# The norm's mean first, and modulation rows between feature tiles, in the opening of a diffusion step

**Profile.** How to read it: one execution, slowest core, us unless ns; L and a number is a source line. 1 busy time by engine, 2 the same in 40 slices (tenths; PEclk the granted TensorE clock), 3 DMA queues, 4 the chain that set the end, 5 groups by cost and what they waited for, 6 DMA issues and landing times. The chain is left out here.

```text
span 2985.8 us, 40338 instructions
## 1 busy us (share of the span) xinstructions
PE 2770.3 (93%) x16562; PEld 2645.8 (89%) x16562; DVE 1298.1 (43%) x2121; ACT 817.6 (27%) x1277; POOL 768.3 (26%) x341
## 2 busy tenths in 40 slices
PE   5995888899999999999899996888999999999997
PEld 4994777899999999999899995448999999999996
DVE  5765886673222222222545444554422222222225
ACT  4211666251111111111532222442511111111113
POOL 1553122442111111111322212324321111111112
PEclk9997999899999999999999997998999999999999
DMA  6433100512111111110224335205021111111101
GB/s 239 141 130 86 22 8 1 219 57 87 41 43 41 42 42 42 42 42 32 108 90 161 135 125 202 101 29 219 8 81 42 40 42 42 41 42 42 42 14 64
DMA packets 57436, 226.08 MB, mean 76 GB/s; under 512 B 7344, under 2 KB 17264, under 8 KB 46832
## 3 DMA queue, kind: packets, MB, share of 16 engines
q1 hardware_dynamic: 55744, 224.07, 21.0%
q10 hardware_dynamic: 1584, 0.51, 0.1%
HBM read 190.47 MB, written 29.88 MB: 74 GB/s over the span
## 5 line engine op out<-in xcount | busy, mean ns | idle before, releaser
L216 PE MATMUL ps<-hh,wi_hi 128*128 128x384 f32 x2112 | 707.9, 335 | 0.0
L217 PE MATMUL ps<-hl,wi_hi 128*128 128x384 f32 x2112 | 705.8, 334 | 0.0
L218 PE MATMUL ps<-hh,wi_lo 128*128 128x384 f32 x2112 | 705.8, 334 | 0.0
L1047 DVE TENSOR_TENSOR hid<-ps,hid 128x384 f32<-128x384 f32 x132 | 73.6, 558 | 989.5 <-ACT hid L771 989.5
L216 PEld LDWEIGHTS ps<-hh,wi_hi 128*128 128x128 f32 x2112 | 396.9, 188 | 1.0 <-issue 0.3
L217 PEld LDWEIGHTS ps<-hl,wi_hi 128*128 128x128 f32 x2112 | 396.7, 188 | 1.0 <-issue 0.3
L218 PEld LDWEIGHTS ps<-hh,wi_lo 128*128 128x128 f32 x2112 | 396.7, 188 | 0.0
L771 ACT ACTIVATE hid<-ps 128x384 f32<-128x384 f32 x132 | 65.0, 492 | 1127.9 <-PE ps L218 1127.9
L897 POOL TENSOR_TENSOR wi_lo<-raw_in,wi_hi 128x2048 fp32r<-128x2048 f32 x44 | 203.0, 4614 | 645.5 <-ACT wi_hi L761 645.4
L1058 DVE SCALAR_TENSOR_TENSOR x<-ps,mod,x 128x128 f32<-128x128 f32 (+1 forms) x704 | 327.1, 512 | 76.9 <-PE ps L218 72.7
L216 PE MATMUL ps<-hid_hi,wo_hi 128*128 128x384 f32 x1056 | 354.0, 335 | 2.8 <-DVE x L1058 2.7
(11 more groups left out here) (245 smaller groups left out, 4338.0 us busy)
## 6 DMA issues: line engine op xcount, KB each, us to landing
raw_in<-in_w_ffn_in_dram SPq DMA_DIRECT2D x44, 1024.0 KB, 4.8
wmt<-in_w_mod_t_dram SPq DMA_DIRECT2D x56, 512.0 KB, 3.5
raw_out<-in_w_ffn_out_dram SPq DMA_DIRECT2D x22, 1024.0 KB, 4.8
gla_spill<-turn SPq DMA_DIRECT2D x24, 576.0 KB, 2.8
oraw<-in_w_in_odd_dram SPq DMA_DIRECT2D x24, 512.0 KB, 4.6
wmt_odd<-in_w_mod_t_dram SPq DMA_DIRECT2D x24, 512.0 KB, 5.9
x<-in_x_dram SPq DMA_DIRECT2D x8, 1152.0 KB, 10.5
wm<-in_w_mod_dram SPq DMA_DIRECT2D x16, 512.0 KB, 11.2
```

The lines of the kernel that those rows point to most:

```text
L216: pe.matmul(acc, w_hi, in_hi, start=first, stop=False)
L217: pe.matmul(acc, w_hi, in_lo, start=False, stop=False)
L218: return pe.matmul(acc, w_lo, in_hi, start=False, stop=last)
L1047: dve.tensor_tensor(hid[:, t], ps[:, 2 * t + 1, 0:CW], hid[:, t], ALU.mult).then_inc(hid_done, 1)
```

**Timings so far.**

| | us |
|---|---|
| median of 3 runs | 2981.57 |
| lowest, highest | 2981.26, 2990.1 |
| profiled execution, its own time | 2987.68 |
| profiled execution, span | 2985.8 |
| TensorE busy (share of the span) | 2770.3 (93%) |

**Reference program.**

```python
m = split(silu(cvec) @ w_mod[l] + b_mod[l], 6)      # for context (c_ctx) and latent (c) tokens
h = rmsnorm(x, norm1_g[l]) * (1 + m[1]) + m[0]      # x: 1152 tokens x 1024 features
q, k, v, u = split(h @ w_in_even)                   # 1024 -> 2048
# attention and pooling, output projection, SwiGLU; then an odd layer (gated linear attention)
```

**Patch.** TensorE's order of calls: the mean's matmuls come ahead of row products 0. Row and column products of groups 0 and 1 then come before the first feature tile. Row products of group g + 2 come behind feature tile 2g, and its column products behind feature tile 2g + 1. The other engines' programs are the same.

```diff
-                modulation_rows(0)
                 pe.wait_ge(cleared, 3)
                 pe.wait_ge(summed, KT)
                 for c in range(NC):
                     mm = pe.matmul(ps[:, c, 0:CW], ones[:], stat[:, cs[c]], start=True, stop=True)
                 mm.then_inc(averaged, 1)
-                modulation_columns(0)
+                for g in range(2):
+                    modulation_rows(g)
+                    modulation_columns(g)
                 for g in range(GROUPS):
-                    if g + 1 < GROUPS:
-                        modulation_rows(g + 1)
-                        modulation_columns(g + 1)
                     first_pair(2 * g)
+                    if g + 2 < GROUPS:
+                        modulation_rows(g + 2)
                     first_pair(2 * g + 1)
+                    if g + 2 < GROUPS:
+                        modulation_columns(g + 2)
```

**Estimate beforehand.** The opening was taken as an unsaturated ring of TensorE, VectorE and ScalarE, with TensorE busy nearly all the time from the second weight pair until attention. TensorE's 0.98 + 2.4 = 3.4 us, with VectorE's earlier end, made 4.2: 2981.6 - 4.2 = 2977.4 us, range 2974 to 2981.

**After the run.** The kernel needs nearly the same time, 0.14% less.

| | before | changed |
|---|---|---|
| median of 20 runs each, us | 2985.97 | 2982.24 |
| lowest to highest, us | 2981.13 to 2990.1 | 2974.98 to 2984.95 |
| profiled execution, its own time / span, us | 2987.68 / 2985.8 | 2982.32 / 2980.4 |

The ratio is 0.9986, 95% interval 0.998 to 0.9993: 4.2 us faster, by the interval 2 to 6 us (the medians themselves lie 3.7 us apart). The effect that was forecast was 4.2 us; the time forecast for the kernel, 2977.4 us with a range to 2981, was missed, because the kernel before now has a median 4.4 us above the one that the forecast started from.

What follows compares the result with a forecast made beforehand.

Steps and rivals of the forecast that it cites:

- VectorE gains more than TensorE: Opening: VectorE, idle 6.57 and 3.72 us for rows, ends its last low part near 64.5 instead of 68.87.
- Start, seams and tail: Opening: 0.98 us from the earlier mean, 2.4 from waits before feature tiles 2 and 4, 0.8 before the second weight pair.
- The strongest way to slower: Opening: row products 2 still at the low clock, group 2's weights late; loses some 3 us, 2984.5 us; slower by over 0.3%: 0.02.

**Why the change came out near its forecast size and the time did not.**

Some terms: the opening ends, for this purpose, where TensorE starts its second weight pair, the first work behind all that the change reorders. Feature tiles are numbered from 0, groups of two tiles from 0 as well. A seam is the place where TensorE makes the modulation rows and columns of the next group between two feature tiles. The tail is ScalarE's Exp for lambda and its SiLU, which stand ahead of its first evictions from PSUM.

What decided the measured outcome: the opening got 5.33 us shorter in the traces, and 4.56 us of that comes with the row products of groups 2 and 3 moved between feature tiles, shown by a run with that part alone, which started the second weight pair at 71.11 us where the kernel before did at 75.67 and the changed one at 70.34. The time of the whole kernel came to 0.9986, or 4.2 us less, with an interval of 2 to 6 us in which 5.3 lies. That the absolute time was missed has one cause ahead of all others: the kernel before takes 2985.97 us over 20 runs, and the forecast started from 2981.6.

The steps in turn:

- *TensorE is unsaturated in the opening and nearly saturated from the second pair to attention, so the gain is kept to the end.* Right up to attention: the lead was 5.33 us at the second pair and 5.36 at the start of attention. Behind that it is borne out by the time alone, 4.2 us with 2 to 6. The lead of 5.4 us at the end of the span can't be held for it, as it lay between 3.1 and 8.8 us on the way, and other pairs of traces don't keep theirs: with only the mean moved first a lead of 0.65 us at the second pair was 4.1 us at the end, and the unchanged program, traced again, went from 0.43 us ahead to 2.7 behind. That 5.33 and 5.4 agree is luck.
- *With the mean's matmuls ahead of row products 0, the 0.98 us for which ScalarE's Ln waited are saved.* Right at the place: Ln began at 27.16 instead of 28.12 without a wait. Tile 0 began 0.78 us earlier, since the low granted clock now also fell on column products 1 (1.87 us, at 0.50, for 1.17). With this part alone tile 0 began 1.00 us earlier, 0.34 us of which went on tiles 0 to 3 at the low clock; the second pair gained 0.65 us, only 0.22 against a second trace of the kernel before, and the time shows nothing (1.0004, 0.9994 to 1.0013).
- *At each of two seams TensorE's wait of 0.81 us for VectorE's copy of the rows and that of 0.40 us for the low part go, 2.4 us in all.* The waits went, all four; the term was too small, at 3.05 us measured. What was left of a seam is 2.67 us (1.86 and 0.81, start to start), not the 2.98 us of the two durations added: with work ready on both sides the next piece starts 0.06 us before the end of the row products and 0.14 before that of the columns, and the columns took 0.95 us for 1.05.
- *VectorE gains more than TensorE, and that counts because lambda and the SiLU behind its last low part hold the first eviction and with it TensorE.* Right in kind, and this was the part most open to doubt; too small in size. VectorE's last low part ended 5.3 us earlier, at 63.55 instead of 68.87 (forecast 64.5). In the kernel before, with the Exp and SiLU put behind the evictions, TensorE went from tile 4 to the second pair without a break, in 12.76 us for 14.50: the tail did hold it. The change cut that stretch to 13.35, so 1.15 us for the 0.8 that the forecast had; TensorE's wait at its end went from 1.57 us to 0.62.
- *The sum: the second pair starts 4.2 us earlier.* It started 5.33 us earlier, or 4.90 against the second trace of the kernel before. Start, seams and tail, with 0.98, 2.4 and 0.8 us forecast, measured 0.78, 3.05 and 1.15, and 0.35 us came from tiles 0 to 3, for which nothing was forecast, as more of the low clock fell on column products 1 and less on them. That the timed 4.2 us equals the forecast to the digit is luck, as its interval is 2 to 6.
- *The strongest way to slower, row products 2 at the low clock and late weights for group 2, some 3 us.* Neither happened: those products took 1.92 us at a granted clock of 1.00, and TensorE had no wait for the weights of groups 2 and 3.
- *2981.6 - 4.2 = 2977.4 us, range 2974 to 2981.* This is the step that failed, by its first number. 2981.6 was the median of three runs, 2981.57, 2981.26 and 2990.1; over 20 runs the kernel before has 2985.97, 4.4 us more, over the whole size of the change. Only three of the 20 are as low as 2981.57, and two of these were among the first three. The figures at hand warned of it: the profiled execution had taken 2987.68 and one of the three runs 2990.1, so two low values of four were taken for the level, with a range narrower than the runs' own spread. With 2985.97 the same sum gives 2981.8, against 2982.24 measured.

Why three runs can differ so: the same program, run again, took 2987.68 us as a median of 10, 1.001 times that of 31 other runs of it (1.0001 to 1.002), and its traced execution was 2.78 us longer. Of that, 2.5 us lie in one stretch of 50 us at the output projection of attention and the second norm, where TensorE waited 3.9 us for GpSimd instead of 2.7 and was busy 1.25 us longer with the same products, at a granted clock of 0.93 instead of 0.97. The wait alone isn't it: with the row products alone moved, the wait was 3.9 us too, and the stretch was the shortest, 49.7 us, at 1.00. That kernel's linear attention took 216.8 us at 0.87, that of the kernel before 220.0 at 0.86. In the stages where TensorE has waits, which products meet the 1.2 GHz level differs between executions; the dense stage of 1180 us repeats within 0.6 us. The Trainium skill, "TensorE: Matmul & The Clock Gate", Part 1, says that how many matmuls run cold varies between runs of one kernel, with a cost of the ramp under 1% of a typical span. The traces here agree on the first: in two traces of the same program the products of tiles 0 and 1 ran at granted clocks of 0.67 and 0.69, and that stretch of 50 us at 0.97 and 0.93. The cost of a ramp by itself is shown by no run here; the times of the kernel before, 2981.13 to 2990.1 us, spread by 0.3%.

What stays open: whether the 1.1 us between the trace's 5.33 and the timed 4.2 is anything but that spread, and where the level of the kernel before lies, for which three sets of runs have 2985.97, 2984.47 and 2987.68. An identical program came out at 1.001, which is 3 us, so times of this number of runs don't tell.

**What to carry to other kernels.**

Where one engine makes a small result, waits for a second to copy it, and uses it, put independent products between the making and the use: the gain is read as the waits at the seam, plus a few tenths for the overlap of neighbours, plus whatever the second engine's earlier end releases further down. Before an absolute time is forecast, hold the median of few runs against the profiled execution's own time; where they differ by more than the change is worth, forecast the difference and widen the range of the time by that spread. For changes under 0.2% compare where the same instruction starts in two traces, right behind the change and not at the end of the span, and run the old kernel again to see what a difference of nothing looks like: here it was 0.43 us at the second pair and 2.7 us at the end.

**What the runs showed of the hardware.**

- The low clock in the opening isn't tied to one instruction. With the mean first, the mean ran in 3.66 and 4.18 us (changed kernel, and mean first alone), where behind the row products it took 2.42, and the row products behind it went from 3.64 to 1.93 and 2.34. That the clock is the cause is read from these lengths: TensorE's clock record in a trace starts only between 24.2 and 27.4 us, and what lies ahead of it is counted as 1.00. As the mean now ends before ScalarE has its table, its length no longer matters.
- The products of feature tiles 0 to 3 took 15.64 us before, 15.29 in the changed kernel and 15.98 with the mean first alone, for 12.88 at full clock (twice the 6.44 us of a pair of tiles at 1.00). The low clock fell on them in one longer stretch in the first two, in two short ones in the third.
- Behind row products 0 the mean took 2.20, 2.42, 2.84 and 3.10 us in four traces (the kernel before twice, the tail moved, the row products alone). The clock record, which opens at full speed, starts at 25.46, 26.14, 26.86 and 27.41 us in these, so the longer mean is the one that had more of its time ahead of it. ScalarE's Ln waited 0.66, 0.98, 1.41 and 1.65 us for it. What the mean first saves is thus itself a range; with it first there was no wait in either trace.
- An unchanged kernel, 10 runs against 31 (medians 2987.68 and 2984.47 us), can lie outside a 95% interval around no change (1.0001 to 1.002).
